# Products of ones in TensorE's first waits, a first weight tile in two loads, and a moved conditioning unit

### What does this kernel compute?

```python
def rmsnorm(x, g):
    y = x * lax.rsqrt(jnp.mean(x * x, axis=-1, keepdims=True) + EPS)
    return y * g

def hybrid_layer(x, norm_g, w_in, ...):          # twice
    proj = rmsnorm(x, norm_g) @ w_in             # w_in: 1024 x 11168
    (..., c_q, c_kv, k_pe, ..., dq, dk, dv, ...) = jnp.split(proj, SPLIT_POINTS, axis=-1)
    ...                                          # three branches, gates
    return x + merged @ w_o

def second_block(x, c, ctx, c_ctx, w_ada, ...):
    mod_x = jax.nn.silu(c) @ w_ada[l] + b_ada[l]
    mod_c = jax.nn.silu(c_ctx) @ w_ada[l] + b_ada[l]
    ...                                          # attention, experts
```

### Which lines change?

TensorE multiplies ones by ones seven times ahead of the sums of squares and sixteen times behind them, into a PSUM tile that is not yet in use. The lora tile is loaded by two DMAs, one for each half of its rows, with a semaphore for the first half; ACT waits for a half instead of the whole. The first conditioning unit of layer 0 is multiplied after the lora tile instead of before it, and its load is issued after tile 1's instead of before it. The instruction that loads the table for the root stands ahead of the squares of x. ACT's wait for the scaled parameters and DVE's wait for the constants stand at later places.

```diff
--- before.py
+++ after.py
@@ -56,7 +56,7 @@
 ADAS = 4
 STACK = 2 * ADAS
 ADA_HEAD = [1, 5]
-ADA_AFTER = [{1: 1, 3: 2, 5: 3, 6: 4, 8: 5, 9: 6, 10: 7}, {4: 5, 7: 6, 10: 7}]
+ADA_AFTER = [{0: 0, 1: 1, 3: 2, 5: 3, 6: 4, 8: 5, 9: 6, 10: 7}, {4: 5, 7: 6, 10: 7}]
 ADA_LOAD = [{2: 1, 4: 2, 6: 3, 8: 4, 9: 5, 11: 6, 12: 7}, {2: 5, 7: 6, 10: 7}]
 UNITS = []
 GROUP_END = {}
@@ -499,6 +499,7 @@
         ada_done = sem("ada_done")
         par_ready = sem("par_ready")
         c_loaded = sem("c_loaded")
+        lora_landed = sem("lora_landed")
         x_loaded = [sem(f"x_loaded{i}") for i in range(2)]
         ones_ready = sem("ones_ready")
         hi_done = sem("hi_done")
@@ -1919,10 +1920,14 @@
                     if n in ADA_LOAD[l]:
                         ada_half(ADA_LOAD[l][n], l)
                     width = W if n else LORA
-                    tile(l, n, slot(n)[:, :, 0:width], columns(wl, a, width))
-                    if n == 0 and l == 0:
+                    if n:
+                        tile(l, n, slot(n)[:, :, 0:width], columns(wl, a, width))
+                    else:
+                        sp.dma_start(slot(0)[:, 0:4, 0:LORA], columns(wl, a, LORA)[:, 0:4, :]).then_inc(lora_landed, 16)
+                        sp.dma_start(slot(0)[:, 4:8, 0:LORA], columns(wl, a, LORA)[:, 4:8, :]
+                                     ).then_inc(landed[slot_of(0, 0)], 16)
+                    if n == 1 and l == 0:
                         ada_half(0, 0)
-                    if n == 1 and l == 0:
                         sp.dma_start(cst[:], consts).then_inc(loaded, 16)
                     if n == 1:
                         latent_weights(l)
@@ -2123,13 +2128,20 @@
                     if i == 3:
                         ins.then_inc(scored, 1)
 
+            def warm(n):
+
+                for _ in range(n):
+                    pe.matmul(flip[:, 0:P], ones, ones, start=True, stop=True)
+
             pe.wait_ge(ones_ready, 1)
+            warm(7)
             sums(0, range(2))
             for l in range(LAYERS):
                 sums(l, range(2, 4))
                 if l == 0:
                     pe.wait_ge(silu_ready, 1)
-                for k in range(ADA_HEAD[l]):
+                    warm(16)
+                for k in range(ADA_HEAD[l] if l else 0):
                     ada_unit(l, k)
                 for u in range(PREP):
                     if u in QUARTER:
@@ -2302,7 +2314,9 @@
                         act.wait_ge(quarter_used, used_count(layer, m))
                     tl = SPLIT[k // 4][0]
                     q = k % 4
-                    if q == 0:
+                    if l == 0 and k < 2:
+                        act.wait_ge(lora_landed, 16)
+                    elif q == 0 or (l == 0 and k == 2):
                         act.wait_ge(landed[slot_of(l, tl)], arrived(l, tl))
                     act.activation(split_part(w_hi, k), raw_part(l, k), ACT.Copy).then_inc(hi_done, 1)
 
@@ -2334,11 +2348,10 @@
                 piece = slice(2 * i, 2 * i + 2)
                 act.activation(squares_x[:, piece, :], x[:, piece, :], ACT.Square).then_inc(squared, 1)
 
+            act.wait_ge(ones_ready, 1)
+            act.activation(stat[:, 0, 15:16], ones[:, 0:1], ACT.Sqrt)
             for i in range(4):
                 squares_of_x(0, i)
-            act.wait_ge(ones_ready, 1)
-            act.activation(stat[:, 0, 15:16], ones[:, 0:1], ACT.Sqrt)
-            act.wait_ge(par_ready, 1)
             for l in range(LAYERS):
                 layer_now[0] = l
                 act.wait_ge(score_free, l * NS + 2)
@@ -2346,6 +2359,8 @@
                 for n in range(4):
                     split_to(l, min(n + 1, PARTS))
                     stream_high(l, n, normed_x)
+                if l == 0:
+                    act.wait_ge(par_ready, 1)
                 for u in range(PREP):
                     if u in QUARTER:
                         k = QUARTER[u]
@@ -2714,9 +2729,9 @@
                     if n:
                         stream_low(l, n - 1, normed_x)
                 stream_low(l, 3, normed_x)
-                if l == 0:
-                    dve.wait_ge(loaded, 16)
                 for u in range(PREP):
+                    if l == 0 and u == SHORT[0]:
+                        dve.wait_ge(loaded, 16)
                     evacuate(l, u)
                 for j in range(NJ + 1):
                     if j < NJ:
```

### Where does the old version spend its time?

One profiled execution on the slowest core, in us unless ns is written; L12 is line 12 of the kernel. 1 busy time (PEld: TensorE's weight loads), 2 busy tenths in 40 slices (PEclk: granted clock), 3 DMA queues, 4 the chain that ended last, 5 costly groups with the idle time before them and its releaser, 6 DMA issues.

```text
span 1902.5 us, 26833 instructions
## 1 busy us (share of the span) xinstructions
PE 1840.4 (97%) x10996; PEld 1199.4 (63%) x10996; DVE 706.9 (37%) x1310; ACT 580.4 (31%) x1047; POOL 561.6 (30%) x252
## 2 busy tenths in 40 slices
PE   7999999999999999999999999999999999999997
PEld 6879999987899999666763444343443444344344
DVE  4775463437664625674441212111211212112112
ACT  4555555445555554433320110010110111110011
POOL 5776786867777877010000000000000000000000
PEclk9999999999999999999999999999999999999999
DMA  8555533485443335515779999999999999999995
GB/s 315 182 197 177 174 137 134 167 295 199 155 175 136 133 134 198 211 49 194 304 301 391 427 429 429 429 428 429 428 429 405 429 428 429 428 428 428 428 427 232
DMA packets 112140, 563.43 MB, mean 296 GB/s; under 512 B 4880, under 2 KB 24464, under 8 KB 87216
## 3 DMA queue, kind: packets, MB, share of 16 engines
q1 hardware_dynamic: 112048, 562.11, 73.8%
HBM read 561.04 MB, written 1.05 MB: 295 GB/s over the span
## 4 chain that ended last, share of the span: by engine, by line
PE 70%; DMA 24%; DVE 4%; issue 1%; ACT 1%; SPq 1%; POOL 0%; DVEq 0%; ACTq 0%
DMA ring<-in_e_in_dram 23%; PE bank L2027 16%; PE score L1130 14%; PE bank L2017 11%; PE mixed L1176 6%; PE bank L1986 3%; PE bank L905 2%; PE bank L915 2%; PE bank L946 2%; PE score L1153 1%; PE bank L1199 1%; PE mixed L2111 1%; PE flip L2092 1%; PE flip L2052 1%; PE score L2078 1%; PE score L973 1%
## 5 line engine op out<-in xcount | busy, mean ns | idle before, releaser
L2442 POOL TENSOR_TENSOR w_lo<-ring,w_hi 128x1024 fp32r<-128x1024 f32 (+1 forms) x216 | 519.2, 2417 | 205.5 <-ACT w_hi L2307 205.2
L1130 PE MATMUL score<-ring,space 128*64 128x512 f32 x1984 | 445.5, 596 | 31.9 <-DMA ring<-in_e_in_dram 30.8
L1130 PEld LDWEIGHTS score<-ring,space 128*64 128x64 f32 x1984 | 140.6, 137 | 324.7 <-issue 254.6
L2307 ACT ACTIVATE w_hi<-ring 128x1024 fp32r<-128x1024 f32 (+1 forms) x216 | 226.3, 1049 | 193.6 <-PE bank L2027 82.1
L2027 PE MATMUL bank<-h_hi,w_hi 128*128 128x256 f32 x896 | 258.4, 288 | 0.1
L2027 PE MATMUL bank<-h_lo,w_hi 128*128 128x256 f32 x896 | 252.2, 281 | 0.0
L2027 PE MATMUL bank<-h_hi,w_lo 128*128 128x256 f32 x896 | 251.0, 280 | 0.0
L1176 PE MATMUL mixed<-ring,space 128*64 128x512 f32 x1024 | 229.1, 600 | 0.0
L1437 ACT ACTIVATE space<-space 128x512 f32<-128x512 f32 x32 | 20.2, 631 | 683.1 <-DVE space L1779 683.1
L1779 DVE TENSOR_SCALAR space<-score 128x512 f32<-128x512 f32 x32 | 22.2, 693 | 403.4 <-PE score L1130 403.4
L2027 PEld LDWEIGHTS bank<-h_hi,w_hi 128*128 128x128 f32 x896 | 168.4, 188 | 2.5 <-issue 2.0
(11 more groups left out here) (385 smaller groups left out, 2346.6 us busy)
## 6 DMA issues: line engine op xcount, KB each, us to landing
ring<-in_e_in_dram SPq DMA_DIRECT2D x123, 2048.0 KB, 23.8
ring<-in_e_out_dram SPq DMA_DIRECT2D x64, 2048.0 KB, 21.9
ring<-in_w_in_dram SPq DMA_DIRECT2D x42, 2048.0 KB, 7.8
ring<-in_w_ada_dram SPq DMA_DIRECT2D x12, 1024.0 KB, 5.2
ring<-in_w_o_dram SPq DMA_DIRECT2D x6, 2048.0 KB, 7.8
ring<-in_w_qkv_dram SPq DMA_DIRECT2D x4, 2048.0 KB, 8.9
ring<-in_w_ada_dram SPq DMA_DIRECT2D x4, 2048.0 KB, 8.8
ring<-in_w_out_a_dram SPq DMA_DIRECT2D x2, 2048.0 KB, 8.4
```

The source lines that it names most:

```text
L1130: ins = pe.matmul(score[HALF * blk:HALF * blk + HALF, which * W:(which + 1) * W], xs[:, 2 * j + r, HALF * hh:HALF * hh + HALF], wk[:, blk ...
L2307: act.activation(split_part(w_hi, k), raw_part(l, k), ACT.Copy).then_inc(hi_done, 1)
L2442: pool.tensor_tensor(split_part(w_lo, k), raw_part(l, k), split_part(w_hi, k), ALU.subtract).then_inc(lo_done, 1)
```

### How fast was the old version?

| | before |
|---|---|
| median of 3 runs | 1904.29 us |
| lowest and highest run | 1898.49 and 1904.66 us |
| span of the profiled execution | 1902.5 us |
| TensorE (PE) busy | 1840.4 us, 97% of the span |
| VectorE (DVE) busy | 706.9 us, 37% |
| ScalarE (ACT) busy | 580.4 us, 31% |
| GpSimd (POOL) busy | 561.6 us, 30% |
| share of the chain that ended last: PE, DMA, DVE | 70%, 24%, 4% |

### What was expected?

Before 22.4 us a serial start, not TensorE's load, was taken to set the end. Terms: -2.2 - 0.4 + 1.0 + 0.5 = -1.1 us against 1904.3; predicted 1902.6 us, range 1897.5 to 1905.5.

### Faster or slower?

New time over old: 1.0028, so close to no change.

| | before | after |
|---|---|---|
| median | 1904.51 us (10 runs) | 1910.18 us (10 runs) |
| lowest and highest run | 1898.49 and 1905.45 us | 1901.42 and 1911.40 us |
| profiled execution: span | 1902.5 us | 1905.0 us |

The ratio is 1.0028 with a 95% interval of 1.0016 to 1.0040: slower by 0.28%.

What follows compares the result with a forecast made beforehand.

Steps and rivals of the forecast that it cites:

- Late tile 2, 0.5 us: Weight load behind the next conditioning load: asked for at some 28 us, landing near 38, its split 0.5 us late for TensorE.
- The sums end 2.2 us earlier: Sums of squares at the start: seven products of ones bring TensorE to fast pace first, ending the sums about 2.2 us earlier.
- The products hold the clock, 0.4 us gained: First lora quarter: sixteen products of ones hold the clock, recovering only slow products behind the second h_lo, some 0.4 us.
- The unit costs 1.0 us on TensorE's path: First conditioning unit, moved from an idle stretch to between lora and dq, where TensorE is full: adds 1.0 us.
- The way named to a slower end: Products of ones fail to speed the sums; late tile 2 holds TensorE 2 to 5 us: about 1908 us; slower 0.04.

### Why was the prediction wrong?

The forecast was a sum of -1.1 us, a time of 1902.6 us and a range of 1897.5 to 1905.5. (The sum doesn't lead to that time: 1904.3 less 1.1 is 1903.2; where the other 0.6 us come from it doesn't say.) The kernel took 1910.18 us, 5.7 us more than before. The main cause is the order of loads in SyncE's queue. The second conditioning unit's load waits until the first unit has been multiplied, as both use one buffer, and it stands ahead of the load of tile 2, the third tile of weights. With the first unit moved behind the lora tile (the first one), that wait ended at 32 us, so tile 2 was asked for at 32.53 us instead of 26.65. With only the two loads exchanged in the queue, and the unit left behind lora, the changed kernel took 1903.79 us, 6.4 us less; the unit moved alone in the kernel before took 1911.49 us, and 1905.51 us with the two loads exchanged.

The loss by its terms, in the two traces, up to the first latent query unit. Unbroken TensorE work begins with the second quarter of the lora tile, at 22.40 us before:

| term | forecast us | measured us | from |
|---|---|---|---|
| start of unbroken TensorE work | -2.2 | -0.07 | 22.33 less 22.40 |
| slow products in lora, quarters two to four | -0.4 | +1.23 | 8.60 less 7.37 |
| the conditioning unit on TensorE's path | +1.0 | +1.05 | its piece in the chain |
| late tile 2 | +0.5 | +3.68 | 1.98 wait, then 0.37 and 1.33 of slower work |
| sum | -1.1 | +5.89 | 60.08 less 54.19 |

7.37 us is the time from 22.40 us to the first product of the next tile (dq0) in the trace of before, at 29.77 us. TensorE before, at that product:

```profile
29.77 0.39 PE L2017 MATMUL bank<-w_hi,h_hi 128*128 128x512 f32 x1
```

Point by point:

- **"Late tile 2, 0.5 us."** This step failed. It said the tile would be asked for at some 28 us and land near 38, which is a request that rides on the earlier start and on faster lora products; neither came, and the unit ended at 31.97 us. The tile was asked for at 32.53 us and landed at 42.63 us; the 10 us between were forecast rightly. The step also priced only TensorE's need for the split weights and left out ACT. ACT works in order: it has the rounding of tile 2's first two quarters ahead of the copy that frees the transpose tile `flip`. While it waited for the tile it couldn't copy, and TensorE waited for the copy. From the landing to TensorE's restart this path took 3.0 us (45.64 less 42.63). So even the forecast's own times hid more than 0.5 us. A landing at 38 us would have let TensorE go on at 41.0; with the earlier start and the faster lora products, 3.8 us together, it would have stood waiting from 39.9 (43.66 in after, less 3.8). That is a wait of 1.1 us, an estimate from these times. The waits of after, 30 to 50 us (engine and work, what it waited for, us in total, times, longest):

```profile
ACT w_hi L2321 <- DMA ring<-in_w_in_dram: 6.7, 1, 6.7
PE flip L2057 <- ACT space L2221: 2.0, 1, 2.0
```

- **What the wait set off.** After those 2.0 us without work TensorE's granted clock fell to 0.50, the 1.2 GHz level, at 47 to 50 us. The 48 products behind took 12.74 us instead of 11.41, and the transposes and the unit ahead of them 0.37 us more. Of the eight kernels' traces, in the three with a late tile 2 these 48 products took 11.87 to 12.74 us, in the five without 11.40 or 11.41. So the late tile cost nearly twice the wait that it caused.
- **"The sums end 2.2 us earlier."** The step was that seven products of ones bring TensorE to its fast pace ahead of the 16 products of the sums. In the profiled execution they did not: the products of ones ran from 1.06 us to 4.39, but the sums' products still started 0.43 us apart up to 9.05 us, and 0.22 us apart only from 9.40 us on. With the two loads exchanged, the one trace of four in which the pace was 0.22 us throughout, the sums took 3.71 us, 1.95 less than before: there the forecast nearly held. In four traces without the products of ones the sums took 5.66, 6.75, 6.66 and 5.70 us, mean 6.19; in four with them 5.16, 5.10, 3.71 and 5.39, mean 4.84. So the gain is 1.35 us on average. In the trace of after, 0.5 us of it was there, and it was used up by a later start of the sums (6.36 against 5.88 us). The root's table load, which now stands ahead of the squares, isn't shown to be the reason: in the four traces with it there the sums began at 6.25 to 6.36 us, in the other four at 5.88, 6.55, 6.74 and 6.69. How much the table load and the two lora halves matter by themselves was not tried.
- **"The products hold the clock, 0.4 us gained."** Wrong in sign here. They kept the full clock through the first lora quarter, where TensorE waits for the second h_lo in any case; the 2.37 us of that wait followed, and the clock fell at 22.9 to 26.2 us (0.51), in work that nothing hides. Before, the low stretch lay at 17.5 to 22.2 us (0.50), and its twelve slow products ended only 0.37 us before the second h_lo let TensorE go on. Here the products moved the low clock from a place where it was free to one where it costs 1.2 us. Three of the four traces with the products show it there; with the products alone in the kernel before, the clock fell earlier, during the sums. From the start of unbroken work to dq0 the four traces with them needed 8.60, 8.44, 8.61 and 6.87 us, mean 8.13, the four without 7.37, 7.04, 7.05 and 7.55, mean 7.25. So of the 1.35 us of the sums 0.9 are lost again on average. The runs agree: with the products of ones alone the kernel before took 1902.60 us against 1903.91, ratio 0.9997 (0.9987 to 1.0006), no difference beyond the interval.
- **"The unit costs 1.0 us on TensorE's path."** Right: 1.05 us on the path; with the unit moved and the two loads exchanged the whole time rose by 1.6 us (1905.51 against 1903.91).
- **The way named to a slower end** is close to what happened: the products failing to speed the sums and a late tile 2 of 2 to 5 us, about 1908 us. It was not taken into the sum, where the late tile stood at 0.5 us, and slower had a chance of 0.04.

The size needs a second look. By the traces, up to the latent queries and with the start of unbroken work taken out, the exchanged loads are worth 3.7 us in the changed kernel and 3.2 us in the kernel before with the unit moved; by the medians 6.4 and 6.0 us. The mean granted clock on record for each run says where much of the rest lies. A span times the share by which its clock was below full speed is an estimate of what the low clock took of that run. On average it is 11.6 us for the changed kernel and 8.4 with the loads exchanged; 16.5 for the unit moved alone and 12.4 with the loads exchanged as well. The mean spans of these pairs lie 5.2 and 6.3 us apart; by the estimate 3.2 and 4.2 us of that are low clock, and the other 2.0 and 2.1 us are as long as the wait of 1.98 us. The fall at 47 us makes 1.5 us of the low clock or somewhat more (3.00 us at 0.50); the rest is met later. The traces show further falls, near 960 to 1010, 1440 to 1460 and 1890 to 1910 us, at other places in each execution. Why the kernels with the late tile lose more to them on average stays open.

### What carries over to other kernels?

When a piece of work moves, look up everything that its end releases, and in an issuing engine's queue everything that stands behind that: here an unrelated load behind a waiting one was asked for 5.9 us later (32.53 against 26.65 us). Follow a late load through every in-order engine that touches it, not only to the consumer of its data. Before filling TensorE's waits, see whether a further wait follows ahead of the dense work: in three of four traces here the low clock was moved from a wait into work. And when a time is forecast from a sum, check that one leads to the other.

### What did the hardware show that was not expected?

The pace of TensorE's first products differs from one execution to the next with the same program: the sums of squares took 5.16, 5.10, 3.71 and 5.39 us in four kernels whose TensorE work is the same up to there. Their products start either 0.43 or 0.22 us apart, and the instant of the change moves. In the first 10 us the view's clock column can't be relied on for it. In the trace of after four products lie in one microsecond and six in the next, and the column has 1.00 for both:

```profile
8.30:9.30 1.00, 1.00 (x4) 1.00 1.03 394
9.30:10.30 1.00, 1.00 (x6) 1.00 1.04 403
```

The first clock record of this trace is a rise to full speed at 9.31 us; the 1.00 ahead of it stands on no record. In the trace of the kernel before with the products of ones alone, whose first record comes at 4.39 us, four products lie in the microsecond from 8 to 9 us, and the column has 0.50. The Trainium skill's page "TensorE: Matmul & The Clock Gate", in its part 1 on the clock gate, says that the activity that sets the clock is looked at in a free-running rhythm that doesn't begin with the kernel, so that the count of slow products varies between runs. The four times agree with that.

Idle times of much the same length had different outcomes. In the trace of after, the clock fell soon after waits of 1.98 us (at 47 us) and 2.37 us (at 22.9 us), but another wait of 2.37 us, ahead of the first lora quarter, left it at 1.00. With the products of ones alone, the same wait of 2.37 us ahead of the second lora quarter was followed by 1.00 as well.
